# Mix weights loaded during the last head pair, and three slab buffers in the feed-forward part of a hybrid decoder block

## The diff under test

The four `wsb` tiles of set 0 are put where the projection weights of attention (`wq`) lie, and set 1 partly under the layer norm's `la` tiles; `ycs` and `h1` move up, and the other tiles of the last stages are laid out anew. The loads of `wsb` set 0 are issued ahead of the reload of `ycs`, those of set 1 right behind it; before, both came after the last attention output. TensorE enters the mix stage once the last scores are read, and waits for `ycs` and `yaT` only at the third product of the first tile. `wsl5` gets a third buffer, and a slab's load waits for the slab three places before it.

```diff
-    ycs = sb("ycs", [128, KC, SEQ], BF16, B1_END)
+    WSB_OFF = YA_END + 88064
+    assert WSB_OFF >= B1_END - 12288
+    ycs = sb("ycs", [128, KC, SEQ], BF16, WSB_OFF + 16384)
...
+    wsl5.append(sb("wsl5_2", [128, KC, 512], BF16, o)); o += 8192
...
-        s_w5 = [sem("w5_%d" % i) for i in range(2)]
+        s_w5 = [sem("w5_%d" % i) for i in range(3)]
...
                     if i + 4 == 2 * NHT:
+                        pool_mix_weights(pool, 0)
                         pool.wait_ge(s_yo, 64 * 8)
                         for kc in range(KC):
                             pool.dma_start(out=ycs[:, kc, :], in_=ycs_d[:, kc, :]).then_inc(s_ycl, 16)
+                        pool_mix_weights(pool, 1)
...
+        def pool_mix_weights(pool, f):
+            b = f % 2
+            srcs = [w_in[:, 5 * D + f * 128:5 * D + (f + 1) * 128], w_in[:, 6 * D + f * 128:6 * D + (f + 1) * 128],
+                    w_conv_out[:, f * 128:(f + 1) * 128], w_attn_out[:, f * 128:(f + 1) * 128]]
+            if f >= 2:
+                pool.wait_ge(s_mm, 16 * (f - 1))
+            for k in range(4):
+                pool.dma_start(out=wsb[b][k][:], in_=wslab(srcs[k])).then_inc(s_wsb[b][k], 16)
...
         def pool_mix(pool):
             pool.wait_ge(s_av, NCH)
-            for f in range(KC):
...
+            for f in range(2, KC):
+                pool_mix_weights(pool, f)
...
         def pe_mix(pe):
-            pe.wait_ge(s_ya, 4 * NP)
+            pe.wait_ge(s_tk, NU)
...
                     if m == 0:
                         pe.wait_ge(s_fd, fd_after[event_at[("st", 0, 1)]])
-                        pe.wait_ge(s_ycl, 16 * KC)
                     for k in range(4):
+                        if m == 0 and k == 2:
+                            pe.wait_ge(s_ycl, 16 * KC)
+                            pe.wait_ge(s_ya, 4 * NP)
                         pe.wait_ge(s_wsb[f % 2][k], 16 * (f // 2 + 1))
...
         def act_mix(act):
             for m in range(32):
                 f = m // 4
+                if m == 0:
+                    act.wait_ge(s_av, NCH)
...
         def slab_wait(pe, p):
             i = slab_index[p]
-            pe.wait_ge(s_w5[i % 2], 16 * (i // 2 + 1))
-            return wsl5[i % 2]
+            pe.wait_ge(s_w5[i % 3], 16 * (i // 3 + 1))
+            return wsl5[i % 3]
...
             for i, p in enumerate(plan):
                 if i >= 2:
-                    wait_slab_used(pool, plan[i - 2])
+                    if i >= 3:
+                        wait_slab_used(pool, plan[i - 3])
                     src = wo_bf if p[0] == "o" else wffin_bf
                     k = p[3] if p[0] == "o" else p[2]
-                    pool.dma_start(out=wsl5[i % 2][:], in_=slabview(src, k)).then_inc(s_w5[i % 2], 16)
+                    pool.dma_start(out=wsl5[i % 3][:], in_=slabview(src, k)).then_inc(s_w5[i % 3], 16)
```

More of the change, by code:

```diff
@@ L169, in build_program @@
     ident = sb("ident", [128, 128], BF16, o); o += 256
-    negones = sb("negones", [128, 128], BF16, o); o += 256
     negblock = sb("negblock", [128, 128], BF16, o); o += 256
@@ L182, in build_program @@
     epsl = sb("epsl", [128, 1], F32, o); o += 32
+    sqj5 = sb("sqj5", [128, D], BF16, o); o += 2048
     assert o <= PERS
@@ L264, in build_program @@
     assert o <= 212800
-    ycs = sb("ycs", [128, KC, SEQ], BF16, B1_END)
+    WSB_OFF = YA_END + 88064
+    assert WSB_OFF >= B1_END - 12288
+    ycs = sb("ycs", [128, KC, SEQ], BF16, WSB_OFF + 16384)
+    assert WSB_OFF + 16384 + 32768 <= 212800
     MIX_OFF = YA_END
@@ L272, in build_program @@
     mixT = sb("mixT", [128, KC, SEQ], BF16, o); o += 32768
[L273 to L277, removed]
+    hT = sb("hT", [128, FC, 512], BF16, o)
+    sg = [[sb("sg%d_%d" % (i, k), [128, 512], F32, o + 2048 * (2 * i + k)) for k in range(2)] for i in range(2)]; o += 22528
+    sl = [sb("sl%d" % i, [128, 512], F32, o + 2048 * i) for i in range(2)]; o += 4096
     gbcA = sb("gbcA", [128, D], F32, o); o += 4096
@@ L280, in build_program @@
     gbcC = sb("gbcC", [128, D], F32, o); o += 4096
+    wsl5 = [sb("wsl5_%d" % i, [128, KC, 512], BF16, o + 8192 * i) for i in range(2)]; o += 16384
+    assert o == WSB_OFF
+    wsb = [[sb("wsb%d_%d" % (i, k), [128, KC, 128], BF16, o + 2048 * (4 * i + k)) for k in range(4)] for i in range(2)]
     u2T0 = sb("u2T0", [128, KC, 512], BF16, o); o += 8192
[L282 to L291, removed]
+    wsl5.append(sb("wsl5_2", [128, KC, 512], BF16, o)); o += 8192
     h1 = [sb("h1_%d" % i, [128, 4, D], F32, o + 16384 * i) for i in range(2)]; o += 32768
+    assert o <= 212800
     o = PERS
@@ L429, in pool_consts @@
             pool.tensor_tensor(out=ident64[:], in0=ident[:, 0:64], in1=ident[:, 64:128], op=ALU.add).then_inc(s_pc, 1)
-            pool.memset(negones[:], -1.0)
             pool.memset(negblock[:], -1.0)
```

## What the kernel has to compute

```python
u = rms_norm(h, pre_mix_g[l])
p = u @ w_in[l]                      # conv input, q, k, v, two gates
gates = jax.nn.sigmoid(p[..., o4:] + gate_b[l])
g_conv, g_attn = jnp.split(gates, 2, axis=-1)
y_conv = conformer_conv(p_glu, dw_w[l], dw_b[l], conv_ln_g[l], conv_ln_b[l], w_conv_out[l])
y_attn = stick_breaking_attention(q, k, v).reshape(B, L, ATTN_W) @ w_attn_out[l]
mix = (g_conv * y_conv + g_attn * y_attn) @ w_o[l]
h = h + rms_norm(mix, post_mix_g[l])
u = rms_norm(h, pre_ffn_g[l])
a, b = jnp.split(u @ w_ffn_in[l], 2, axis=-1)
f = (jax.nn.silu(a) * b) @ w_ffn_out[l]
h = h + rms_norm(f, post_ffn_g[l])
```

## Where the time went without the edit

| | |
|---|---|
| median time of 3 runs | 1967.49 us (1966.58 to 1967.84) |
| profiled execution, its own time | 1964.9 us |
| its span, slowest core | 1963.4 us (cores 1942.6 to 1963.4) |
| TensorE busy (matmul) | 1513.4 us, 77% |
| VectorE, ScalarE, GpSimd busy | 60%, 51%, 12% |
| attention ends, first mix matmul | 1128.4 us, 1140.7 us |
| last mix matmul | about 1362.8 us |
| DMA share, 1100 to 1120 and 1120 to 1140 us | 0.96 and 0.79 |
| TensorE busy, 1500 to 1600 us | 92.35 of 100 us |
| one W_o slab's 16 matmuls, in the chain | 3.47 us |

### One profiled run, no edit

How to read it: one execution, slowest core, us unless ns; L and a number is a source line. 1 busy time by engine, 2 the same in 40 slices (tenths; PEclk the granted TensorE clock), 3 DMA queues, 4 the chain that set the end, 5 groups by cost and what they waited for, 6 DMA issues and landing times.

```text
span 1963.4 us, 31405 instructions; the slowest of 8 cores (1942.6 to 1963.4 us)
## 1 busy us (share of the span) xinstructions
PE 1513.4 (77%) x9928; PEld 679.4 (35%) x10056; DVE 1180.9 (60%) x1500; ACT 1002.5 (51%) x1541; POOL 236.5 (12%) x332
## 2 busy tenths in 40 slices
PE   1787788777888788845432379999599899999998
PEld 1433334233333333421110134444244344444443
DVE  4398899898998989987779722222323233233212
ACT  4576667676766667768787512122334144143211
POOL 4001111101020110011232121110011000000000
PEclk9999889898998899965555589999799999999999
DMA  9297969687868587687677672451576343342231
GB/s 197 53 120 119 113 108 118 107 120 104 124 103 119 98 114 116 113 159 144 147 158 143 171 92 28 43 86 58 178 196 180 129 150 129 141 160 108 106 130 43
DMA packets 425744, 236.79 MB, mean 121 GB/s; under 512 B 375520, under 2 KB 400224, under 8 KB 417904
## 3 DMA queue, kind: packets, MB, share of 16 engines
q0 software_dynamic: 121840, 134.76, 33.4%
q1 hardware_dynamic: 303744, 100.02, 28.1%
HBM read 179.53 MB, written 34.60 MB: 109 GB/s over the span
## 4 chain that ended last, share of the span: by engine, by line
PE 41%; DVE 21%; DMA 15%; issue 11%; ACT 6%; SPq 4%; DVEq 1%; POOL 0%; ACTq 0%; POOLq 0%
DVE left L876 16%; PE pp L1175 13%; PE pp L994 11%; DMA attT<-att 8%; PE pp L1187 8%; PE pp L520 3%; DVE att L897 2%; PE pp L1149 2%; SPq L927 2%; DMA wsl<-wo_bf 2%; SPq L916 2%; DMA xt<-x 1%; DMA wsl<-wffin_bf 1%; DMA ls<-yc_d 1%; ACT nt L796 1%
## 5 line engine op out<-in xcount | busy, mean ns | idle before, releaser
L876 DVE TENSOR_TENSOR_SCAN left<-nt,left 128x513 bf16<-128x513 f32 x384 | 482.3, 1299 | 5.3 <-ACT nt L796 4.9
L799 ACT ACTIVATE tk<-pp 128x1024 bf16<-128x1024 f32 (+2 forms) x320 | 287.9, 900 | 207.4 <-DVE att L897 205.8
L796 ACT ACTIVATE nt<-pp 128x1024 f32<-128x1024 f32 (+2 forms) x320 | 289.7, 905 | 55.0 <-PE pp L743 24.8
L1175 PE MATMUL pp<-u2T,wsl 128*128 128x512 bf16 x1378 | 309.1, 380 | 10.6 <-DVE hT L1297 5.3
L739 PE MATMUL pp<-kp,qp 64*128 64x512 bf16 (+3 forms) x640 | 131.5, 405 | 154.0 <-ACT tk L799 135.5
L897 DVE TENSOR_TENSOR att<-tk,left 128x1024 bf16<-128x1024 bf16 (+2 forms) x320 | 200.0, 625 | 54.3 <-DMA attT<-att 54.3
L876 DVE TENSOR_TENSOR_SCAN left<-nt 128x129 bf16<-128x129 f32 (+3 forms) x256 | 197.4, 814 | 54.1 <-ACT nt L796 53.8
L1297 DVE TENSOR_TENSOR hT<-pp,sl 128x512 bf16<-128x512 f32 x88 | 60.3, 690 | 254.4 <-PE pp L1175 241.5
L1175 PEld LDWEIGHTS pp<-u2T,wsl 128*128 128x128 bf16 x1408 | 136.7, 98 | 177.3 <-issue 18.2
L1234 ACT ACTIVATE sl<-pp 128x512 f32<-128x512 f32 x88 | 52.2, 597 | 225.7 <-PE pp L1175 221.0
L1187 PE MATMUL pp<-wfo,hT 128*128 128x512 bf16 x690 | 151.8, 379 | 5.8 <-DVE hT L1297 5.1
(11 more groups left out here) (117 smaller groups left out, 1694.0 us busy)
## 6 DMA issues: line engine op xcount, KB each, us to landing
wsl<-wffin_bf POOLq DMA_DIRECT2D x44, 1024.0 KB, 5.4
wsl<-wo_bf POOLq DMA_DIRECT2D x16, 1024.0 KB, 6.6
wffin_bf<-w_ffn_in POOLq DMA_DIRECT2D x22, 512.0 KB, 7.6
xt<-x SPq DMA_DIRECT2D x16, 512.0 KB, 8.8
yc_d<-yst POOLq DMA_DIRECT2D x32, 256.0 KB, 4.0
ls<-yc_d POOLq DMA_DIRECT2D x32, 256.0 KB, 3.7
la<-yc_d POOLq DMA_DIRECT2D x32, 256.0 KB, 5.8
h<-x SPq DMA_DIRECT2D x16, 512.0 KB, 5.7
```

What stands on the lines that cost most here:

```text
L796: act.activation(out=nt[k % 3][:, :, 512 - w:512], in_=z[:, :, 512 - w:512], func=AF.Sigmoid, scale=-0.125).then_inc(s_nt, 2)
L799: act.activation(out=tk[k % 3][:, :, 512 - w:512], in_=z[:, :, 512 - w:512], func=AF.Sigmoid, scale=0.125).then_inc(s_tk, 1)
L876: dve.tensor_tensor_scan(out=left[:, par, i, hh, 513 - w:514][:, ::-1], data0=nt[k % 3][:, hh, 512 - w:513][:, ::-1], data1=nt[k % 3][:, h ...
L1175: mm = pe.matmul(bank(2 * r + k), w[:, kc, 256 * k + fi * 128:256 * k + (fi + 1) * 128], u2T[g % 2][:, kc, :], start=kc == 0, stop=kc == K ...
```

## Measured

Faster: a run takes 1.1% less time than it did.

The kernel became faster: 1947.59 us against 1967.66 us (medians of four runs), a ratio of 0.9888 with a 95% interval from 0.9859 to 0.9917. In 10 of the 44 runs in this document, one of each four above among them, some cores had a lower clock and the time was longer; these runs count in the two medians above and in that of the first experiment, and in no other number. The other three runs of the changed kernel took 1941.46, 1943.57 and 1951.61 us.

The account below looks back on a forecast made before the run. It took the DMA transposes and weight wait to hold the chain at attention's end, and TensorE, partly waiting for slabs, the feed-forward part. 1967.5 - 6 - 18 = 1943.5 us; predicted 1944 us, range 1935 to 1957.

Parts of the forecast that it names:

- the first term: Attention end and mix start: 10.8 us weight wait removed, attention end 3 to 8 us later, net gain about 6 us.
- the second: Feed-forward part: slabs asked for two slabs ahead, 18 of 23 us of slab waits gained.
- The wait of 10.8 us for the first mix weights goes away.: Start of the mix stage: 10.8 us come off the chain, with about 1 us of waiting for the last output copy.
- I estimate the attention end 3 to 8 us later.: End of attention: 4 MB of weights read during the transposes, beside the 4 MB convolution output reload, cost 3 to 8 us.
- A slab asked for two slabs ahead removes the waits, 18 of 23 us.: Feed-forward part: W_o slab waits of 20.5 us and feed-forward slab waits of 2.5 us, 18 us taken as gained.
- The 18.0 us of TensorE's waits for the norm chain (`u2b`) stay, and the earlier third slab competes there with the loads of the residual: Feed-forward part: the norm chain sets the 18.0 us, so they stay; the third slab competes with residual loads there.
- Slower, if the weight reads starve the transposes, at 30 us.: Attention end: three transpose waits cost 30 us, convolution output late, 3 us more in feed-forward: about 1972 us; slower 0.03.

Follow-up runs that it names:

- the first experiment: Third slab buffer and new layout as in the changed kernel, but all mix weights issued after the last attention output: 1934.97 us, ratio 0.9835.

## Looking back

### Why the prediction was right in its total and wrong in its terms

The main cause of the measured outcome is the third buffer for the 1 MB weight slabs of the last stage: TensorE no longer waits for W_o slabs (20.5 us before), and the matmuls that ran at a lower clock behind these waits take 11.0 us less. With this buffer alone (all mix weights loaded late, as before) the kernel took 1934.97 us, a ratio of 0.9835 (0.9806 to 0.9864); with the early mix weights alone and two slab buffers the ratio was 1.0003 (0.9979 to 1.0027). The full change took 1947.59 us, 20 us less than before.

The prediction was 1944 us, from 6 us gained at the start of the mix stage and 18 us in the last stage. The total came close by luck, as two misses cancelled: on the mean of the cores in the profiled executions the first term was a loss of 4.4 us, and the second a gain of 29.1 us.

- *The wait of 10.8 us for the first mix weights goes away.* Right: TensorE starts the mix stage right behind the last attention output. With the first of the two early weight sets loaded some 140 us earlier still, where it disturbs nothing that shows, and the second late, the stretch from the second to last attention output to the mix stage fell from 46.9 to 36.5 us. These 10.4 us are nearly all of what TensorE had waited for the weights before, 8.9 to 13.8 us on the eight cores. That TensorE may also enter the mix stage ahead of the last output copy is part of them and was not measured apart.

- *"I estimate the attention end 3 to 8 us later."* This step failed. The weights beside the reload of the convolution output cost 10.9 us for the first set (that stretch took 47.4 us with it there, 36.5 us with it 140 us earlier) and 3.9 us for the second (51.3 us with both, 47.4 us with the first alone), 14.8 us in all, against a gain of 10.4 us. What was mis-sized is the hold-up of the DMA transposes of the attention weights: TensorE's waits for them were 11.9 to 14.0 us on the eight cores before and 25.0 to 26.6 us after. One transpose of 13 us held the chain before; after, on core 5, it was three issues of 8.2 to 9.5 us one behind the other and five of 2.1 to 3.7 us. The three long ones end at 1129 us, about when the last part of the reload lands (at most 27.0 us after issues that end at 1105 us). The rule that fits is in the Trainium skill, page "DMA: Bandwidth & Descriptors", section "Queues, rings and completion order": each DMA engine takes turns between the queue rows that have work, a packet at a time. The trace agrees in this much: the transposes got through, but more slowly while GpSimd's loads were moving. Whether packet turns alone make an issue last 9 us no run here shows.

- *A slab asked for two slabs ahead removes the waits, 18 of 23 us.* The mechanism was right: the W_o slab waits went from 20.5 us to none, feed-forward slab waits stayed at about 3 us. The term was mis-sized, 29.1 us instead of 18, mainly since it left out the clock. Behind six of the seven W_o slab waits, those of 2.3 to 4.6 us, TensorE's granted clock fell, in the one place looked at closely from 1.00 to 0.50 (2.4 to 1.2 GHz), where 16 matmuls took 5.3 instead of 3.6 us. This was in the trace before, as a mean of 434 ns for the W_o matmuls against 380 ns for the feed-forward ones, and it is 384 ns after. It is 11.0 us on core 0; with 21.3 us less idle time ahead of these matmuls that makes 32.3 us, and the last stage there became 31.7 us shorter (604.7 to 573.0 us). With two slab buffers put back and the rest of the change kept, the waits (21.2 us) and the slow matmuls (433 ns) came back together. The Trainium skill describes the pattern on the page "TensorE: Matmul & The Clock Gate", section "HAM oscillation — how this bites in real kernels": waits for operands between short pieces of work make each piece start at the lower clock. By that section the price of throttled time is half of it. The trace agrees on the price: the clock was 0.66, 0.50 and 0.99 in three windows of 2 us there, so 1.7 us of full clock were missing, and the 16 matmuls took 1.7 us longer. It differs in the order: the matmuls behind the wait began at the upper clock and fell to the lower one a little later.

- *The 18.0 us of TensorE's waits for the norm chain (`u2b`) stay, and the earlier third slab competes there with the loads of the residual.* The first is right to the digit; of the second nothing shows, since the waits there are the same 18.0 us in four pieces with the longest at 8.2 us.

- *Slower, if the weight reads starve the transposes, at 30 us.* This happened by half: 14.8 us, which ate the whole gain of the early weights. The last stage kept its gain (574.3 us with the early weights, 573.5 us without).

### What to carry to other kernels

A load moved off the critical path has to go where the DMA engines have room, not only where its destination is free: the same 2 MB of weights gave 10 us when issued 140 us earlier, and nothing when issued beside a 4 MB reload and the last transposes (47.4 us for the stretch, against 46.9 before). Price a short wait of TensorE with the slow matmuls behind it: 20.5 us of waits cost 31 us here, and the higher mean time of one matmul group against its neighbours gives it away. When two halves of a change are summed, time each alone; here one half carried all of it, and the total of a forecast can be right with both terms wrong.

### What was not expected of the hardware

The issue of one DMA transpose, which the sequencer of SyncE took 2.1 to 3.7 us for at the end of attention on core 5, took 8.2 to 9.5 us while 8 MB of other loads were queued (4 MB of mix weights and the 4 MB reload of the convolution output). The view puts this time on the issuing sequencer and not on the transfer. With the reload alone, or with the reload and 2 MB of weights, the same hold-up shows mainly as one long transfer (13.0 us on core 0 of the kernel before, 21.3 us on core 7 with the second set loaded late). So a crowded DMA can show up as a slow issuer or as a slow transfer, and both rows have to be looked at.
